# Windowed attention rebuilt around a stationary V: masks, sums, keys, projection and convolution rearranged

**Profile.** One profiled execution on the slowest core, in us unless ns is written; L12 is line 12 of the kernel. 1 busy time (PEld: TensorE's weight loads), 2 busy tenths in 40 slices (PEclk: granted clock), 3 DMA queues, 4 the chain that ended last, 5 costly groups with the idle time before them and its releaser, 6 DMA issues.

```text
span 3849.2 us, 62848 instructions; the slowest of 8 cores (3820.0 to 3849.2 us)
## 1 busy us (share of the span) xinstructions
PE 2935.1 (76%) x20545; PEld 1632.1 (42%) x20752; DVE 1811.0 (47%) x2973; ACT 1559.6 (41%) x2934; POOL 810.7 (21%) x919
## 2 busy tenths in 40 slices
PE   1999657848999777778679976695799976666664
PEld 1444533324444544545334455342344444443443
DVE  0444465314444365665434446542344445555554
ACT  1444423014444364564344433300344445555454
POOL 0000520532222112112200034044122221111221
PEclk9999878979999899999889988897899988888888
DMA  9441644981222623422553236379322251211111
GB/s 184 101 110 45 141 105 98 251 253 61 105 110 77 156 73 89 142 79 83 121 127 102 66 101 144 82 214 258 118 105 95 79 151 67 68 68 67 67 68 46
DMA packets 188551, 430.62 MB, mean 112 GB/s; under 512 B 56592, under 2 KB 80784, under 8 KB 184912
## 3 DMA queue, kind: packets, MB, share of 16 engines
q0 software_dynamic: 75056, 215.53, 20.9%
q1 hardware_dynamic: 113184, 211.06, 18.9%
HBM read 354.95 MB, written 131.07 MB: 126 GB/s over the span
## 4 chain that ended last, share of the span: by engine, by line
PE 55%; DMA 11%; DVE 10%; issue 10%; ACT 6%; SPq 5%; POOL 1%; DVEq 0%; ACTq 0%; POOLq 0%; another core or an unknown queue 0%
PE ps L475 25%; PE ps L483 8%; PE ps L1710 6%; DMA arena<-wmod 3%; DVE arena L1827 3%; ACT arena L1772 3%; SPq L1254 3%; SPq L1243 3%; PE ps L820 2%; DMA xres<-arena 2%; PE ps L1634 2%; PE ps L1647 2%; PE ps L436 2%; DMA arena<-xres 2%; DVE arena L421 1%
## 5 line engine op out<-in xcount | busy, mean ns | idle before, releaser
L475 PE MATMUL ps<-arena 128*128 128x512 bf16 (+1 forms) x4874 | 1046.5, 370 | 10.7 <-DVE arena L462 3.7
L475 PEld LDWEIGHTS ps<-arena 128*128 128x128 bf16 x4976 | 482.8, 98 | 521.8 <-issue 21.5
L1772 ACT ACTIVATE arena<-ps,arena 128x642 bf16<-128x642 f32 (+2 forms) x528 | 415.0, 786 | 332.2 <-DVE arena L1827 171.4
L1827 DVE TENSOR_REDUCE arena<-ps 128x1 f32<-128x642 f32 (+2 forms) x528 | 424.1, 805 | 210.0 <-PE ps L1637 201.0
L483 PE MATMUL ps<-arena 128*128 128x512 bf16 x1528 | 356.9, 384 | 21.3 <-DMA arena<-win 17.6
L1634 PE MATMUL ps<-mask_s,identb_s 128*128 128x384 bf16 (+1 forms) x512 | 173.0, 338 | 254.2 <-ACT arena L1772 230.3
L1936 POOL TENSOR_TENSOR arena<-arena 128x512 f32<-128x512 f32 x132 | 167.0, 1265 | 867.5 <-DVE arena L1885 867.2
L401 ACT ACTIVATE arena<-arena 128x1024 bf16<-128x1024 f32 x136 | 142.9, 1051 | 412.1 <-DMA arena<-xres 394.9
L1139 PE MATMUL ps<-arena 128*128 128x512 bf16 x1066 | 243.3, 388 | 30.6 <-DVE arena L1207 29.4
L647 DVE SCALAR_TENSOR_TENSOR arena<-arena,ps 128x512 bf16<-128x512 f32 x64 | 154.2, 2410 | 237.6 <-PE ps L483 237.5
L1647 PE MATMUL ps<-identb_s,arena 128*128 128x128 bf16 x2560 | 238.8, 225 | 19.9 <-DVE arena L1865 10.8
(11 more groups left out here) (155 smaller groups left out, 4188.9 us busy)
## 6 DMA issues: line engine op xcount, KB each, us to landing
xres<-arena SPq DMA_DIRECT2D x256, 128.0 KB, 4.4
arena<-xres SPq DMA_DIRECT2D x16, 2048.0 KB, 13.8
arena<-xres POOLq DMA_DIRECT2D x16, 2048.0 KB, 10.1
arena<-wmod POOLq DMA_DIRECT2D x12, 2048.0 KB, 23.5
arena<-win POOLq DMA_DIRECT2D x10, 2048.0 KB, 27.5
arena<-xres SPq DMA_DIRECT2D x34, 512.0 KB, 9.0
arena<-x SPq DMA_DIRECT2D x32, 512.0 KB, 11.2
sA<-arena POOLq DMA_DIRECT2D x32, 512.0 KB, 3.9
```

Source lines behind the costliest of these rows:

```text
L475: mm = pe.matmul(p[:, :nt], Win[:, c, m * 128:(m + 1) * 128], h[:, c, :nt], start=c == 0, stop=c == KC - 1)
L1772: act.activation(b["p"][u % 3][:, :g.nk + 2], PS[:, r0:r0 + g.nk + 2], AF.Exp, bias=sq[:, 1, g.hh:g.hh + 1], scale=1.0, accum_out=sq[:, 2, ...
L1827: dve.reduce_max(sq[:, 1, g.hh:g.hh + 1], PS[:, g.wc0:g.wc0 + g.nk + 2], AX.X, negate=True).then_inc(*max_set.up(l, u))
```

**Old kernel.**

- time, median of 3 (lowest, highest): 3852.52 us (3851.26, 3859.54)
- the profiled execution: its time, its span: 3850.74 us, 3849.2 us
- spans of the eight cores: 3820.0 to 3849.2 us
- busy share of the span: TensorE, VectorE, ScalarE, GpSimd: 76%, 47%, 41%, 21%
- first and last exponential of the attention (line 1772): 1317.4 us, 3802.3 us

**Reference program.**

```python
s_win = einsum('bnqhgd,bnkhd->bnhgqk', qb, kw) * scale       # own, earlier and later block of 128 keys
s_win = where(|qpos - kpos| <= 128 and kpos inside, s_win, NEG_INF)
s_ctx = einsum('bnqhgd,bchd->bnhgqc', qb, kc) * scale        # 256 context keys
p_win, p_ctx = _sink_softmax([s_win, s_ctx], sink_b)         # the sink adds to the denominator alone
o = einsum(p_win, vw) + einsum(p_ctx, vc)
y_c = cb * _dwconv(cc * cx, c_conv_w) * silu(cg)             # 3 taps
y_d = att * silu(ag)
x_new = x + gt * (concatenate([y_c, y_d]) @ w_out)
# after the last layer: _rmsnorm(x, final_norm)
```

**Change tried.** Per unit: the mask is added on the two outer key tiles alone and brings the sink's column with it (one operand of 258 columns from the table `mk`, not 384 plus 2), and the own tile's keys are a matmul without a mask. The keys of both key heads lie once in `kf`, side by side on the partitions, so that the projection has 26 column tiles of 128, not 27. The query heads are paired across the key heads by a new order of weights.

Per tile of 128 queries: the values are ten matmuls of 512 columns, with V (64 channels beside 64 zeros) stationary and the transposed weights of four heads moving, so that the result comes out by channel; its transposes fall away. The reciprocal denominators are spread into diagonals by GpSimd and brought to the channels by two matmuls of 512 columns (`sums`); VectorE applies them with the gate in two products. All copies of transposed weights go to ScalarE. The output projection is dealt out by tile, the convolution by channel group, into the steps; in layer 3 the final norm goes by tile, its root is a power on GpSimd, not a Sqrt of ScalarE.

```diff
-ODD_IN = 3328 + 128
+ODD_IN = 3328
...
-            if g.nwin:
-                w0 = g.win[0] * 128
-                pe.matmul(PS[:, g.wc0:g.wc0 + g.nwin], identb, maskt[:, g.moff:g.moff + g.nwin], start=True, stop=False)
-                pe.matmul(PS[:, g.wc0:g.wc0 + g.nwin], lq, kdup[g.hk][:, w0:w0 + g.nwin], start=False, stop=True)
-            pe.matmul(PS[:, g.cc0:g.cc0 + LC], lq, kdup[g.hk][:, L:L + LC], start=True, stop=True)
-            pe.matmul(PS[:, g.cc0 + LC:g.cc0 + LC + 2], identb, sinkb[:, g.hh, :], start=True, stop=True
-                      ).then_inc(*s_mm.up(l, u))
+            pe.matmul(PS[:, s0:s0 + g.nm], identb, mk[:, g.hh, g.m0:g.m1], start=True, stop=not g.own)
+            if g.lo and g.hi:
+                pe.matmul(PS[:, s0:s0 + 260].rearrange("p (t c) -> p t c", t=2)[:, :, 0:128], lq,
+                          kf[:, (i - 1) * 128:(i + 3) * 128].rearrange("p (t c) -> p t c", t=2)[:, :, 0:128], start=False, stop=True)
...
+            if g.own:
+                pe.matmul(PS[:, g.c0 - 128:g.c0], lq, kf[:, i * 128:(i + 1) * 128], start=True, stop=True)
+            pe.matmul(PS[:, g.c0:g.c0 + LC], lq, kf[:, L:T], start=True, stop=True).then_inc(*s_mm.up(l, u))
...
+            for t, (kt, _) in enumerate(g.keys):
+                mm = pe.matmul(bank(6), Vz[:, kt, 2 * half:2 * half + 2, :], pT[half][:, t, :, :],
+                               start=half == 0 and t == 0, stop=half == 1 and t == nk - 1)
...
+        for s in range(n_steps(l)):
+            q, h = s // 8, s % 8
+            if s < nu:
+                scores(s)
+            if 0 <= s - 2 < nu:
+                turn(s - 2)
+            if h == 7 and q < nq:
+                values(q, 0)
+            if h == 3 and 0 <= q - 1 < nq:
+                values(q - 1, 1)
+            if h == 4 and 0 <= q - 1 < nq:
+                sums(q - 1)
+            slot = c3_slots(l, s)
+            if slot is not None:
+                short_conv(*slot, s)
+            if h == 0 and 0 <= q - 2 < nq:
+                project(q - 2, 0)
+            if h == 2 and 0 <= q - 2 < nq:
+                project(q - 2, 1)
...
-            if 0 <= u < nu and u % 3 != 2:
+            if 0 <= u < nu:
                 act.wait_ge(*p_tr.at(l, u))
...
+                act.copy(b["pT"][g.half][:, :nk, g.c, :], bank(4 + u % 2).bitcast(BF16)[:, :nk * 128].rearrange("p (t k) -> p t k", t=nk)
+                         ).then_inc(*pT_a.up(l, u))
...
+            if l == 3 and h == 5 and 0 <= q - 2 < nq:
...
+                act.activation(b["junk"], b["X"][j % 2][:, qi, :], AF.Square, accum_out=b["fst"][t % 2][:, 0:1]).then_inc(*fsq_set.up(t))
...
-        act.activation(b["fst"][:, 4:8], b["fst"][:, 0:4], AF.Sqrt, bias=epsc, scale=1.0 / D).then_inc(*frt_set.up(l, j))
+                pool.tensor_tensor(fst[:, 2:3], fst[:, 1:2], negh[:, 0:1], ALU.pow).then_inc(*frs_set.up(t))
```

More of the change, by code:

```diff
@@ L1513, in emit @@
     odiag_set = sig("odiag_set")
[L1514 removed]
+    mk_set = sig("mk_set")
+    half_set = sig("half_set")
     qpad_zero = sig("qpad_zero")
@@ L1602, in steps, with att_tiles, __init__ @@
[L1602 to L1609, removed]
+    def att_tiles(l):
+        return [(j, qi, t0 + 128 * qi) for j, (stx, t0, nt) in enumerate(blocks) if stx == 0 or l < 3 for qi in range(nt // 128)]
+    class Unit:
+        def __init__(self, tiles, u):
+            self.q, self.hh = u // 8, u % 8
+            self.j, self.qi, self.tq = tiles[self.q]
+            i = self.tq // 128
+            stx = blocks[self.j][0]
+            self.i = i
+            self.own = stx == 0
+            self.lo = self.own and i > 0
+            self.hi = self.own and i + 1 < NTX
+            self.m0 = 0 if self.lo else 128
+            self.m1 = 258 if self.hi else 130
+            nm = self.m1 - self.m0
+            self.nm = nm
+            first = nm + (128 if self.own else 0)
+            self.s0 = (u % 2) * 1024 + 512 - first
+            self.c0 = (u % 2) * 1024 + 512
+            self.n = first + LC
+            self.keys = []
+            if self.lo:
+                self.keys.append((i - 1, 0))
+            if self.hi:
+                self.keys.append((i + 1, nm - 128))
+            if self.own:
+                self.keys.append((i, nm))
+            self.keys += [(NTX + t, first + 128 * t) for t in range(NTC)]
+            self.half, self.c = self.hh // 4, self.hh % 4
@@ new lines, in n_steps, with mod_tiles, c3_slots @@
+    def n_steps(l):
+        return 8 * len(att_tiles(l)) + 17
+    def mod_tiles(l):
+        nt = len(att_tiles(l))
+        return [nt // 4, nt // 2, (3 * nt) // 4]
+    def c3_slots(l, s):
+        tiles = att_tiles(l)
+        if s in (1, 3, 5):
+            return (0, s // 2)
+        if s % 8 != 6 or s // 8 >= len(tiles):
+            return None
+        j, qi, _ = tiles[s // 8]
+        if qi == 0:
+            return (j, 3)
+        nb = tiles[-1][0] + 1
+        return (j + 1, qi - 1) if j + 1 < nb else None
@@ L1611, in pe_odd_att, with last_tile @@
+    def last_tile(l, j):
+        return max(q for q, (jj, _, _) in enumerate(att_tiles(l)) if jj == j)
     def pe_odd_att(l, b, n, nxt):
         begin(pe, n)
[L1613 to L1616, removed]
+        tiles = att_tiles(l)
+        nq, nu = len(tiles), 8 * len(tiles)
+        kf, Vz, diag, qpad, p_, pT, mix, mk = (b["kf"], b["Vz"], b["diag"], b["qpad"], b["p"], b["pT"], b["mix"], b["mk"])
@@ L1644, in turn @@
             if u >= 2:
-                pe.wait_ge(*pT_copied(l, u - 2))
-            for t in range(g.nk // 128):
-                mm = pe.transpose(pTv[:, t * 128:(t + 1) * 128], p_[u % 3][:, t * 128:(t + 1) * 128], identb)
+                pe.wait_ge(*pT_a.at(l, u - 2))
+            for t, (_, o) in enumerate(g.keys):
+                mm = pe.transpose(pTv[:, t * 128:(t + 1) * 128], p_[u % 3][:, o:o + 128], identb)
             mm.then_inc(*p_tr.up(l, u))
[L1650 to L1676, removed]
@@ L1678, in finish_block, with values @@
-        def finish_block(j, g, step):
+        def values(q, half):
+            g = Unit(tiles, 8 * q + 4 * half)
+            if half == 0 and q > 0:
+                pe.wait_ge(*mixd_set.at(l, q - 1))
+            pe.wait_ge(*pT_a.at(l, 8 * q + 4 * half + 3))
+            nk = len(g.keys)
+            for t, (kt, _) in enumerate(g.keys):
+                mm = pe.matmul(bank(6), Vz[:, kt, 2 * half:2 * half + 2, :], pT[half][:, t, :, :],
+                               start=half == 0 and t == 0, stop=half == 1 and t == nk - 1)
+            mm.then_inc(*o_mm.up(l, q, half))
@@ new lines, in sums @@
+        def sums(q):
+            if q == 0:
+                pe.wait_ge(*half_set.at(l))
+                pe.wait_ge(*mixc_set.at(l, *c3_slots(l, 6)))
+            if q >= 1:
+                pe.wait_ge(*out_set.at(l, q - 1, 1))
+            if nxt is not None and q + 1 in mod_tiles(l):
+                pe.wait_ge(*mod_set.at(nxt, mod_tiles(l).index(q + 1)))
+            for half in range(2):
+                pe.wait_ge(*dr_set.at(l, q, half))
+                mm = pe.matmul(bank(7), b["half"][:, half, :], b["dr"][half], start=half == 0, stop=half == 1)
+            mm.then_inc(*r_mm.up(l, q))
@@ L1714, in pe_odd_att @@
-        for step in range(ns):
-            if step < nu:
-                scores(step)
-            if 0 <= step - 2 < nu:
-                if step - 2 >= 0:
-                    released(step - 2, l, units, nu)
-                turn(step - 2)
-            if 0 <= step - 4 < nu:
-                values(step - 4)
-            if 0 <= step - 6 < nu and units[step - 6][2] == 7:
-                finish_tile(step - 6, step)
-            if nxt is not None and step in MOD_STEPS(nu):
-                pbank_released(l, units, step)
-                pe_mod(nxt, MOD_STEPS(nu).index(step), b["wst"], 4)
@@ new lines, in short_conv, with project @@
+            if s > 8:
+                pe.wait_ge(*g2_set.at(l, s // 8 - 1))
+            elif s > 1:
+                pe.wait_ge(*mixc_set.at(l, 0, c - 1))
+            for k in range(3):
+                mm = pe.matmul(bank(7)[:, :nt], diag[:, c, k, :], b["ccx"][j % 2][:, c, k:k + nt], start=k == 0, stop=k == 2)
+            mm.then_inc(*c3_mm.up(l, j, c))
+        def project(q, h):
+            j, qi, _ = tiles[q]
+            if q == 0 and h == 0:
+                pe.wait_ge(*wout_in.at(l))
+            if h == 0:
+                pe.wait_ge(*mixd_set.at(l, q))
+                pe.wait_ge(*mixc_set.at(l, j, 3))
+                slot = c3_slots(l, 8 * (q + 1) + 6)
+                if slot is not None:
+                    pe.wait_ge(*mixc_set.at(l, *slot))
+            else:
+                pe.wait_ge(*out_set.at(l, q, 0))
+            for c in range(KC):
+                mm = pe.matmul(bank(7), mix[j % 2][:, c, qi * 128:(qi + 1) * 128], b["Wout"][:, c, h * 512:(h + 1) * 512],
+                               start=c == 0, stop=c == KC - 1)
+            mm.then_inc(*out_mm.up(l, q, h))
@@ new lines, in pe_odd_att @@
```

(240 more changed lines are left out.)

346 lines of the change are left out of this document (74 added, 272 removed).

**After the run.** The edit saved 7.8% of the run time.

The changed kernel took 3556.81 us (median; 3554.11 to 3560.31) where the kernel before, timed beside it, took 3856.03 us (3851.26 to 3861.45). The ratio is 0.9224, 95% interval 0.9207 to 0.9242: 299 us, 7.8%, faster. In some later executions the cores of one die showed a lower granted clock and took longer; every ratio here leaves those out.

A forecast was written before the change was run, and what follows sets the result against it. Attention was taken as bound by turns and block ends, dealt tiles by ScalarE plus about 2 us; savings of about 95, 185 and 30 us, less some 5, led to 3550 us, range 3460 to 3650.

The forecast's parts named there:

- ScalarE's wait of 150.9 us: Attention of layer 3: ScalarE idles 150.9 us for the last additions before the final norm, part of the block ends' cost.
- ScalarE's work in a tile: Attention of layers 1 and 3: ScalarE, taking all copies, is the busiest engine, 12.6 and 13.8 us per tile of eight units.
- 2 us for scores that are held up: Attention tiles: a projection half of 1.8 us delays the next scores beyond what two score buffers hide, about 2 us a tile.
- ScalarE's term: Attention tiles: exponentials at 0.90 us and copies at 0.68 us, 12.6 us a tile, 13.8 with layer 3's Square.
- the forecast of 12.1 us: Attention tiles: TensorE's scores, transposes, values, sums, projection and convolution need 12.1 us a tile, nearly tying with ScalarE.
- 34 tiles at 14.5 us for 17.4: Attention of layer 1: each tile falls from 17.4 to 14.5 us, saving about 95 us.
- ends that give back 5 us: Ends of the stages: they become longer and cost some 5 us of the saving.
- The dropped column tile: Two TensorE-bound projection stages: 8 matmuls fewer in each of 8.5 blocks, about 30 us saved.
- The strongest way to the other side: Attention steps: insertions stall the in-order loop of scores, maximum, exponential; 22 us a tile, about 3960 us; chance of slower 0.04.

**Why the prediction was right.**

**The main cause of the measured outcome** is that TensorE's convolution and output projection no longer run in one piece at the end of every block of 512 tokens, with no scores issued, but in pieces between the scores of other units. With that alone undone, everything else as changed, the kernel took 3748.4 us, ratio 0.9735 against 0.9224: about two thirds of the gain went, and the attention of layer 1 took 621.9 us, as much as the 618.4 of the kernel before. In that kernel a block of four tiles and its end takes about 72 us in layer 3, in the changed one 60. The prediction named this, and its bounds held: 3550 us forecast, 3556.81 measured. Whether dealing the piece out would bring as much in the kernel before, without the new values and masks, was not tried.

**Layer 3 gained more through the norm.** The prediction read from ScalarE's wait of 150.9 us ahead of the final norm that layer 3 loses more at its block ends. That was right: the kernel before with the norm alone issued some steps later was about 71 us faster (ratio 0.9816), and its layer 3 took 627.6 us, not 697.6. With projection and convolution in one piece, but the norm by tile and all else as changed, layer 3 took 601.0 us. So the 195 us of layer 3 split into 98 for the dealing (601.0 to 502.6), 70 for moving the norm (697.6 to 627.6) and 27 for the rest. That rest was not taken apart; in it is the norm's new form, which has no Sqrt, so that 16 table loads of 1.28 us in layer 3 became one (an estimate of 19 us from these two numbers).

**The tile's pace was forecast well, in part by luck.** The prediction took ScalarE's work in a tile, 12.6 us in layer 1 and 13.8 in layer 3, and added 2 us for scores that are held up: 14.5 and 15.7 us. A tile that nothing else disturbs takes 14.41 and 14.89 us. In layer 1 the second half of the projection of two tiles shows it:

```profile
1743.95 1.89 PE ps L1742 x8
...
1758.36 1.89 PE ps L1742 x8
```

But ScalarE's work is not what the pace is built on. With half of the projection's matmuls left out, 1.76 us a tile less for TensorE and no less for ScalarE, the kernel was 102 us faster, 1.55 us a tile; with a third of the copies back on VectorE, 1.8 us a tile less for ScalarE, it was no faster (14 us above, the two intervals just touching, and VectorE was the busier for it). A dealt tile of layer 3, which has the Square on ScalarE, is 0.48 us longer than one of layer 1, not 1.2 as forecast. ScalarE's term was too large besides: with projection and convolution in one piece, where ScalarE is the busiest engine, a tile takes 12.12 us in layer 1 and 13.09 in layer 3. The copies were counted at 0.68 us each, but behind an exponential the chain shows 0.58. A tile of layer 3 as a window, first of that kernel, then of the changed one (columns: length, then TensorE, its weight loads, VectorE, ScalarE and GpSimd busy, then clock, DMA share and GB/s):

```profile
3317.65:3330.74 13.09, 9.82 (x87) 6.04 (x84) 8.85 (x14) 12.25 (x27) 3.38 (x6) 1.00 0.16 55
```

```profile
3302.60:3317.49 14.89, 12.87 (x103) 7.94 (x103) 10.84 (x17) 12.36 (x27) 5.87 (x7) 1.00 0.38 116
```

In the changed kernel TensorE is busy for 12.87 of 14.89 us, more than any other engine; the forecast of 12.1 us for it was nearer than that of 13.8 for ScalarE (12.36). The prediction said that a projection half would hold up the next scores; the timeline of the same tile shows it (start, length, engine, line; in brackets idle time before and what ended it):

```profile
3310.12 1.89 PE L1742 MATMUL ps<-arena 128*128 128x512 bf16 x7
...
3311.63 0.10 PEld L1663 LDWEIGHTS ps<-arena,identb_s 128*128 128x128 bf16 x1
...
3311.85 0.27 PE L1663 MATMUL ps<-arena,identb_s 128*128 128x258 bf16 x1
...
3312.50 0.83 DVE L1893 TENSOR_REDUCE arena<-ps 128x1 f32<-128x642 f32 x1 [0.56 <-PE ps L1673]
...
3313.48 0.80 ACT L1785 ACTIVATE arena<-ps,arena 128x642 bf16<-128x642 f32 x1 [1.05 <-PE ps L1682]
...
3314.14 1.89 PE L1742 MATMUL ps<-arena 128*128 128x512 bf16 x8 [0.80 <-DVE arena L1883]
```

The first score matmul (line 1663) starts only when the projection half is all but through, the maximum of these scores (line 1893) ends at 3313.33 us, and ScalarE has then stood 1.05 us. The second half waits 0.80 us for VectorE to empty the one bank that both halves use. The Trainium skill's page "TensorE: Matmul & The Clock Gate", section "The mechanism" of its part 3, says that matmuls start and end in program order while weight loads may go ahead; the trace agrees: the weights of the score are loaded at 3311.63 us, while the projection runs, and its matmul starts at 3311.85.

**Layer 1 saved 71 us, not 95.** The forecast was 34 tiles at 14.5 us for 17.4. From the first exponential to the last it was 579.8 us before and 510.4 after, 17.05 and 15.01 us a tile; behind the last exponential 38.6 and 36.8. So the old tile was taken 0.35 us too long, 12 us over 34 tiles: its window had a share of block ends that the whole stretch has not, since the last block's end lies behind the last exponential. The new tile was taken 0.5 us too short, 17 us: three tiles, which carry the matmuls that prepare the next layer (line 322), took 18.2 to 19.1 us and not 14.41, and the first two of the stage about 19 us. The sum had neither.

**Layer 3 saved 195, not 185**, and here errors cancelled. From the first exponential to the last it was 650.7 us before and 475.8 after, 20.3 and 14.9 us a tile, where the forecast had 21.5 and 15.7: both too long. The tail from the last exponential to the end became shorter, 46.9 to 26.8 us, where the prediction had ends that give back 5 us: the old tail held a whole block's projection and norm, the new one little more than a tile's.

**The dropped column tile saved less than the 30 us forecast.** The projection stage of layer 3 became 11.9 us shorter (417.9 to 406.0), where 8 matmuls in each of 8.5 blocks at 0.22 us are 15 us; why not the whole 15 is open. For layer 1 no saving is shown: its first exponential came 8.8 us earlier (1317.4 to 1308.6), but it came at 1326.3 us in the kernel before with the norm alone moved, where everything up to there is the same. That the total came within 7 us of the forecast is thus luck in part: layer 1 and the column tile gave less, layer 3 and the ends more.

**The strongest way to the other side** was that three inserted pieces a tile stall the loop of scores, maximum and exponential until a tile takes 22 us. The stalls are real, as the two waits above show, but a tile loses 2.0 us to TensorE's idle time in all (14.89 less 12.87), and undealt tiles at 13.09 us are only 1.8 us faster. Its sum does not come out either: 22 us a tile would add 34 x 4.6 and 32 x 0.5 us to the 3852.5 measured before, 172 us, and the dropped column tile would take 30 off, so nearer 4000 us than 3960.

How the new value matmuls, the masks and the keys share the small rest was not tried one by one; together, with the piece undealt, they gain nothing that layer 1 shows (621.9 against 618.4 us).

**What to carry to other kernels.**

A long piece of matmul work at the end of a block stops a pipeline of small steps that alternates between engines; the piece's length is then paid in full, however low every engine's busy share is. Deal it out in pieces and check the pace by the busiest engine's work in one round plus the waits that the pieces bring: here 20.4 us at a block's end, 5.1 us for each of its four tiles, became 1.8 us a tile. Anything that an engine in that loop waits for in order (a norm, a table load) is worth moving some steps back by itself.

**What the runs showed of the hardware.**

The stretch with more idle time of TensorE also had the lower granted clock: in layer 3's attention it was 0.87 of full speed (2.4 GHz) in the kernel before, with TensorE idle for 256.5 of 697.6 us, and 0.98 in the changed one, with 92.6 of 502.6 us idle. In the kernel before the clock fell at the block ends. Three windows of one of them (length, TensorE's busy us; the last three columns are granted clock, DMA share and GB/s):

```profile
3301.64:3315.61 13.97, 13.92 (x65) 6.34 (x67) 4.84 (x7) 0.00 (x0) 8.31 (x7) 1.00 0.00 0
3316.60:3335.40 18.80, 0.82 (x14) 0.62 (x12) 7.09 (x8) 8.16 (x14) 5.52 (x8) 0.66 0.31 119
3335.40:3340.20 4.80, 4.78 (x42) 3.48 (x43) 2.51 (x5) 3.57 (x8) 0.95 (x2) 0.57 0.94 306
```

The projection ran at full speed; TensorE then did next to nothing for 18 us while the norm held the exponentials, and the first scores after it ran at 0.57, near the lower of the clock's two levels (1.2 and 2.4 GHz). What the clock alone gave was not measured apart. It does not explain the dealing: the block of 72 us with the piece undealt had a granted clock of 0.98, a dealt block of 59.5 us had 1.00.

Switching ScalarE's function table cost little more than the load. In the timeline of the kernel before, at a block's end:

```profile
3407.08 0.19 ACT L1981 ACTIVATION_READ_ACCUMULATOR arena<-arena 128x1 f32 x1
3407.34 1.28 ACT L1984 ACT_TABLE_LOAD   x1
3408.64 0.30 ACT L1984 ACTIVATE arena<-arena,epsc 128x4 f32<-128x4 f32 x1
```

From the end of one instruction (3407.27) to the start of the next (3408.64) it is 1.37 us. The Trainium skill's page "ScalarE: Activation LUTs", section "What ACT_TABLE_LOAD costs", has the same load, about 1283 ns, but adds a drain of about 1380 ns to a total of 2.66 us; this trace shows no such drain.
